# Fetching the expert weights of every pair in contraction halves

### Which function is being tuned?

```python
def expert_block(args):
    xblk, e = args
    hid = jax.nn.silu(xblk @ w1[e]) * (xblk @ w3[e])
    return hid @ w2[e]
...
for l in range(DEPTH):
    ...  # mixer, attention, layer norms
    ff = hierarchical_moe(x, wr_group[l], br_group[l], wr_expert[l], br_expert[l],
                          w1[l], w3[l], w2[l])   # top 1 of 4 groups, top 2 of its 8 experts
    x = layer_norm(ALPHA * x + ff, ln_g[l, 2], ln_b[l, 2])
```

### Which lines change?

Every pair of both layers is now handled as pairs 0 and 15 were. Tile j of a pair holds contraction half j % 2 of the two matrices, as two transfers of 1 MB with 8 KB in each partition; the even tile of each product is released by `mid_filled`, half way through H or Y, and the odd one at its end. The order of work on TensorE, the number of its instructions, the slots and their rotation stay; inside Y, the matmuls of both column halves now alternate between two banks by contraction half.

```diff
-HALVED = (0, PAIRS - 1)
+HALVED = tuple(range(PAIRS))
 MID_FILLS = 3
```

### What did one profiled run look like?

The page is one execution under the profiler, slowest core; times in us unless marked ns, Lnnn a source line. Parts: engine busy times, 40 slices in busy tenths (PEclk is TensorE's granted clock), DMA queues, the critical chain, the costliest instruction groups (busy, mean ns, idle before and its releaser), DMA issues.

```text
span 1689.2 us, 18143 instructions
## 1 busy us (share of the span) xinstructions
PE 1578.8 (93%) x7464; PEld 936.1 (55%) x7464; DVE 702.2 (42%) x1151; ACT 340.3 (20%) x532; POOL 89.0 (5%) x119
## 2 busy tenths in 40 slices
PE   8999999999999999999989998999799998989994
PEld 6879877844534444343478877868344343334431
DVE  4756344733233223232645365247433332333336
ACT  4233441111111111111221213331111111111110
POOL 3000000101000000000000000001000000000000
PEclk9999999999999999999999999998799999999997
DMA  9225311799999999999642223035799999999992
GB/s 309 92 84 186 138 50 75 298 372 419 367 427 426 422 426 426 427 428 423 268 145 93 90 96 125 1 122 231 311 403 427 426 426 428 427 426 427 427 422 100
DMA packets 71220, 490.47 MB, mean 290 GB/s; under 512 B 7377, under 2 KB 7457, under 8 KB 43489
## 3 DMA queue, kind: packets, MB, share of 16 engines
q1 hardware_dynamic: 62704, 468.73, 67.9%
q0 software_dynamic: 8432, 20.55, 3.4%
HBM read 491.35 MB, written 6.29 MB: 295 GB/s over the span
## 4 chain that ended last, share of the span: by engine, by line
PE 74%; DMA 19%; DVE 4%; issue 1%; ACT 1%; SPq 1%; DVEq 0%; POOLq 0%
PE ps L738 30%; PE ps L1053 17%; DMA ring<-in_w_dram 12%; DMA area_x<-in_w_dram 7%; PE ps L1093 7%; PE ps L1043 3%; PE ps L1106 2%; PE ps L1107 2%; PE ps L1080 2%; PE ps L910 2%; PE ps L933 2%; PE ps L1022 1%; PE ps L780 1%; PE ps L842 1%; DVE xs L1495 1%
## 5 line engine op out<-in xcount | busy, mean ns | idle before, releaser
L1053 PE MATMUL ps<-ring,area_b 128*64 128x512 f32 x1424 | 402.1, 599 | 26.6 <-DMA ring<-in_w_dram 17.0
L1053 PEld LDWEIGHTS ps<-ring,area_b 128*64 128x64 f32 x1424 | 130.4, 138 | 222.7 <-issue 222.7
L1797 DVE TENSOR_TENSOR area_a<-area_a,ps 64x512 f32<-64x512 f32 x64 | 69.4, 1084 | 412.4 <-ACT area_a L1341 412.2
L1093 PE MATMUL ps<-ring,area_a 128*64 128x512 f32 x736 | 198.4, 595 | 0.0
L1475 DVE TENSOR_TENSOR w_lo<-ring,w_hi 128x2048 fp32r<-128x2048 f32 x50 | 112.4, 2288 | 123.8 <-ACT w_hi L1224 123.7
L1817 DVE TENSOR_TENSOR xs<-xs,ps 128x512 f32<-128x512 f32 x240 | 151.1, 683 | 26.1 <-PE ps L1107 24.4
L1341 ACT ACTIVATE area_a<-ps 64x512 f32<-64x512 f32 x64 | 37.9, 592 | 512.1 <-PE ps L1053 457.7
L1804 DVE SCALAR_TENSOR_TENSOR y_lo<-ps,gate_of,y_hi 128x512 fp32r<-128x512 f32 x64 | 48.0, 751 | 203.8 <-ACT y_hi L1350 203.8
L1053 PE MATMUL ps<-area_x,area_b 128*64 128x512 f32 x272 | 123.2, 607 | 4.1 <-DMA ring<-in_w_dram 4.1
L1224 ACT ACTIVATE w_hi<-ring 128x2048 fp32r<-128x2048 f32 x50 | 93.1, 1912 | 112.0 <-PE ps L738 105.8
L1093 PEld LDWEIGHTS ps<-ring,area_a 128*64 128x64 f32 x736 | 60.9, 137 | 95.9 <-issue 95.9
(11 more groups left out here) (232 smaller groups left out, 1871.1 us busy)
## 6 DMA issues: line engine op xcount, KB each, us to landing
ring<-in_w_dram SPq DMA_DIRECT2D x135, 2048.0 KB, 23.0
area_x<-in_w_dram SPq DMA_DIRECT2D x23, 2048.0 KB, 22.3
ring<-in_w_dram SPq DMA_DIRECT2D x38, 1024.0 KB, 17.7
area_kv<-in_w_dram SPq DMA_DIRECT2D x10, 2048.0 KB, 25.5
ring<-in_w_in_odd_dram SPq DMA_DIRECT2D x6, 2048.0 KB, 8.0
ring<-in_wk_x_dram SPq DMA_DIRECT2D x4, 2048.0 KB, 8.3
ring<-in_wv_x_dram SPq DMA_DIRECT2D x4, 2048.0 KB, 11.9
ring<-in_wq_x_dram SPq DMA_DIRECT2D x4, 2048.0 KB, 7.7
```

The lines of the kernel that those rows point to most:

```text
L1053: mm = pe.matmul(dst[half * SLOTS:(half + 1) * SLOTS, :], xgt[:, k, b * SLOTS:(b + 1) * SLOTS], w[half][:, k * HID:(k + 1) * HID], start=( ...
L1093: mm = pe.matmul(dst[b * SLOTS:(b + 1) * SLOTS, :], hidt[b][:, q, :], w[b][:, q * D + h * HALF:q * D + (h + 1) * HALF], start=(q == 0), st ...
L1797: dve.tensor_tensor(hid[b].rearrange("s (q p) -> s p q", q=4), silu_sb.rearrange("s (p q) -> s p q", q=4), ps[SLOTS:P, H_BANKS[b], :].rear ...
```

### How long did it take before?

| what | value |
| --- | --- |
| time, median of 3 | 1689.29 us |
| the profiled execution: time, span | 1691.11 us, 1689.2 us |
| TensorE matmul busy | 1578.8 us (93%), 7464 instructions |
| VectorE, ScalarE busy | 702.2 us (42%), 340.3 us (20%) |
| moved by DMA | 490.47 MB, mean 290 GB/s, 71220 packets |
| queue of SyncE (q1) | 62704 packets, 468.73 MB |

### What was predicted before the run?

The fetch of expert weights was taken to set the pace; +11 us for the price of a byte, -2.5 at the layer ends and -3 for early releases gave +5.5 us: 1695 us, range 1687 to 1702.

### Did it help?

Slower: a run takes 0.56% more time than it did.

The changed kernel took 1701.31 us (median of 5 runs, 1697.09 to 1701.57) against 1689.63 us for the kernel before in the same runs. The ratio is 1.0056, with a 95% interval of 1.0042 to 1.0069: slower by 7 to 12 us, 9.5 by the ratio.

The account below looks back on a forecast made before the run.

Parts of the forecast that it names:

- the grain: Expert loops: products start on half their weights and free them half way, about 3.5 us sooner; -2.5 and -3 us.
- The expert loops are paced by the fetch: Expert loops of both layers: fetching weights sets the pace, 29.7 us a pair, stream saturated some 680 us together.
- The price of a byte: Saturated expert loops: engine time per MB rises 1.6 to 1.7% with halved pairs, +11 us, all on the path.
- The rival that it named: Pair 15's 419 GB/s belongs to the stream's end; only grain left, about 1684 us; faster by over 0.2%: chance 0.2.
- Half-way releases refill the stream where it stalls on slots early in each loop: Early in each expert loop: slots released 3.5 us sooner save at most that once a layer, about -3 us together.
- At the ends of the layers the grain gives 2 to 3 us: Layer ends: pair 14's 3.5 us partly met again by waits at pair 15; 1 us a layer, -2 to -3 in all.
- TensorE's own work stays equal: Whole kernel: the change leaves TensorE's own work equal, with no term in the sum.

### Why was the prediction right in its direction and price, and wrong on the grain?

The main cause of the slowdown: the weights arrive in runs of 8 KB a partition instead of 16 KB, and the saturated DMA engines then deliver 420 GB/s instead of 426. With the same tiles in one transfer each, the same releases and the same order of work, and only the two halves of each tile fetched in swapped order so that a run is 8 KB, the kernel took 1.0063 times as long (1.0044 to 1.0082), 10.7 us more; the whole change measured 1.0056, 9.5 us. Against this price the forecast set a gain from the finer grain: a product starts on half of its weights, and frees that half half way through.

**The expert loops are paced by the fetch.** Right. The DMA engines are full in both kernels over 690 us of the two loops, and 1.4% of rate over 690 us is 9.8 us. Kernels that kept whole matrices in each tile, with the releases as before, and only fetched them in 8 KB runs lost the same: 9.5 us and 10.1 us with two transfers for each tile, 10.7 us with one.

**The price of a byte, read from the one pair that was halved already.** Right as a mechanism, and close in size. The prediction took +1.6 to 1.7% of engine time per MB and +11 us from 23 us of trace. By that measure the price was higher: from 460 to 780 us the queue took 37.7 engine-us per MB before (98.4% of 16 engines for 133.55 MB) and 38.5 after (99.0% for 131.55 MB), 2.1% more. Its share of the engines rose as well, so that it moved only 1.5% less, and with the price alone the loops were 9 to 11 us longer. The rival that it named, that the lower rate belonged to the end of the stream, fell: the rate is 419 to 420 GB/s from 450 us on.

The page "DMA: Bandwidth & Descriptors" of the Trainium skill, under "Why small descriptors are slow (HBM only)", names a fixed overhead for each packet. The traces agree that a price hangs on the packet even at 8 KB: at 426 GB/s one of the 16 engines moves 16 KB in 0.615 us, and at 420 GB/s in 0.624 us, so an estimate from these rates is 9 ns for the one packet more; from the engine-us per MB above it is 13 ns.

**Half-way releases refill the stream where it stalls on slots early in each loop, -3 us for both layers.** This is the step that failed: it gave nothing in layer 0 and about 0.9 us in layer 1. In layer 0 the stream still dips at 440 to 450 us (308 GB/s before, 322 in the change's first profile, 280 in its second). SyncE's waits from 340 to 480 us show why, the kernel before first (in us: total, times, longest; L649 and L656 are the lines that issue the expert transfers):

```profile
SPq L649 <- PE ps L834: 20.3, 1, 20.3
SPq L649 <- PE ps L842: 18.4, 1, 18.4
```

```profile
SPq L656 <- PE ps L834: 20.3, 1, 20.3
SPq L656 <- PE ps L842: 18.3, 1, 18.3
```

The two longest waits are for slots that hold matrices of the next layer's attention keys (L834 and L842 are those products), not expert weights. The wait for L842 ends at about 343 us, ahead of the loop's first product; the one for L834 is that of the dip. In the chain the last L834 product ends at 445.99 us before and at 449.24 in the change, and both streams are full again only after it. Halving the expert tiles doesn't release these slots sooner. (The 427 GB/s that the forecast sets beside the dip's 308 is the rate of the kernel before from 600 to 700 us.)

Layer 1's loop holds no such matrix, and there the early releases did help. Two kernels profiled on one occasion, the change and one with whole matrices in the same 8 KB runs, moved 407 and 395 GB/s from 1225 to 1245 us and 421 and 415 GB/s from 1245 to 1265 us. That is 0.36 MB more, 0.9 us of the stream.

**At the ends of the layers the grain gives 2 to 3 us.** The mechanism shows, and the size was too high. In the same two profiles the change started the last Y product of layer 0 0.7 us earlier than whole matrices in 8 KB runs did: TensorE starts its product on half of the weights and then waits for the other half. Over both loops, from the first hidden product to the last Y product, the gain was 1.9 us (932.22 us against 934.07), of which 0.9 us is layer 1's early part, so about 1 us is left for the two ends. The grain is thus worth about 2 us instead of 5.5, which is most of why the time lay above the forecast of 1695 us: about +10 for the price and -2 for the grain. This figure rests on one pair of profiles; by device time the two kernels stood at 1.0052 (1.0039 to 1.0065) and 1.0060 (1.0048 to 1.0072), and a grain that gives nothing isn't excluded.

**TensorE's own work stays equal.** Its instructions did (7464 matmuls in both), but from 365 to 370 us the granted clock in the change's profile was 0.54, near the lower of its two levels (1.2 and 2.4 GHz), where the kernel before had 1.00, after the same hidden products of pair 0 in the same 13.88 us. The output product of pair 0 took 9.46 us there instead of 7.09. A kernel with the change in layer 1 alone, its layer 0 as before, had 0.57 there and lost 2.3 us in that product, and a second profile of the change had 0.87 and lost 1.7. So part of the 10.6 us by which the change's profiled span was longer may be chance. The forecast had no term for it and its range of 1687 to 1702 us held the time only just. Some of the remaining spread of 2 to 3 us between runs isn't accounted for.

### What carries over to other kernels?

Where the DMA engines are full, count packets as well as bytes: going from 16 KB to 8 KB a partition cost 1.4% here, which is more than the earlier starts and releases gave back. Before a finer tile is credited with earlier releases, look up which tile the stalled queue is waiting for; where it was another one, the finer grain gave nothing. The gains lay at the start of one loop and at the ends; halving only a few more pairs there, with long runs in the saturated middle, is what these runs suggest and no run tried.

### What did the runs show that was not expected?

- **Two transfers over 64 partitions each halve the rate.** The same bytes in 16 KB runs, but each tile as two transfers of 64 partitions, came at 223 GB/s instead of 426, with the engines full, and the kernel took 2363.89 us. The page "SBUF — State Buffer" of the Trainium skill, under "Door 1: The DMA port swizzle", says that the bandwidth depends on how many of the 16 ports the partitions reach, and that partitions 0 to 63 reach only every second one. The trace agrees with its half.
- **SyncE's issues can block without cost.** In the change an issue took 2131 ns at the median and up to 6300, and the chain puts 17% of the span on it; with two transfers of 8 KB runs for each whole matrix it took 432 ns at the median (2132 at most), and with one 468. The rate was 419 to 421 GB/s in all three. Which limit the change's issues meet wasn't settled.
